# VectorE makes the low part of the fourth unit of each slab in the groups

### What does this kernel compute?

```python
def mixer(u, w_in, ...):
    proj = u @ w_in                                  # (272, 2048) @ (2048, 14368)
    z, xbc, dt_raw, cf_in, gate_raw = jnp.split(proj, [OFF_Z, OFF_XBC, OFF_DT, OFF_CF], axis=-1)
    xbc = jax.nn.silu(causal_dwconv(xbc, ssd_conv_w, ssd_conv_b))
    ...
    y = ssd_chunked(padl(xs), padl(dt), a, padl(bm), padl(cm))[:, pad:]   # state space scan, chunks
    y = gated_rmsnorm(y + ssd_d * xs, z, ssd_norm_w)
    y_ssd = y @ ssd_out
    c = causal_dwconv(c_val * jax.nn.sigmoid(c_gate), cf_dw_w, cf_dw_b)   # 31 taps
    y_cf = jax.nn.silu(layer_norm(c, cf_ln_g, cf_ln_b)) @ cf_out
    return (g_ssd * y_ssd + g_cf * y_cf) @ w_o
```

### Which lines change?

In the slabs of the groups GpSimd leaves out unit 3, and VectorE subtracts it with the same operation, at five places of its order in each group. Units 0 and 2 stay with the accumulating transfers, unit 1 with GpSimd. Slabs outside the groups are as before.

```diff
 BY_DMA = (0, 2)
+BY_DVE = (3,)
...
                     if q in BY_DMA:
                         add_raw(s, q)
-                    else:
+                    elif q not in BY_DVE:
                         low_parts(s, (q,))
...
+            def low_part(s, q):
+                dve.wait_ge(hi_ready, s * UNITS + (q + 1))
+                dve.tensor_tensor(wlo[q][:, :, :], raw[q][:, :, :], f32(whi[q][:, :, :]), ALU.subtract).then_inc(
+                    lo_ready[q], 1)
+
+            def low_parts(s):
+                for q in BY_DVE:
+                    low_part(s, q)
...
+                s = g * 5 + S_GROUP
+                low_parts(s)
                 if not first:
                     norm_glu(g - 1)
...
                 last_taps(0, 5)
                 short_conv(g, 0)
+                low_parts(s + 1)
                 last_taps(5, 13)
                 short_conv(g, 1)
...
                 last.then_inc(seg_ready, 1)
+                low_parts(s + 2)
                 last_taps(13, 19)
...
                                   ALU.mult).then_inc(xtm_ready, 1)
+                low_parts(s + 3)
                 last_taps(19, 24)
...
                     s_ready, 1)
 
+                low_parts(s + 4)
                 dve.wait_ge(y_done, g + 1)
```

### What did one profiled run look like?

One profiled execution on the slowest core, in us unless ns is written; L12 is line 12 of the kernel. 1 busy time (PEld: TensorE's weight loads), 2 busy tenths in 40 slices (PEclk: granted clock), 3 DMA queues, 4 the chain that ended last, 5 costly groups with the idle time before them and its releaser, 6 DMA issues.

```text
span 2569.5 us, 32990 instructions
## 1 busy us (share of the span) xinstructions
PE 2104.4 (82%) x11222; PEld 1504.7 (59%) x11222; DVE 1349.8 (53%) x2197; ACT 784.5 (31%) x1048; POOL 1409.7 (55%) x882
## 2 busy tenths in 40 slices
PE   3999999999699999997288879876777777777776
PEld 2999988999699999997144334422223222222232
DVE  6456766677403222217876556756445444444444
ACT  3566656666336655442110111111101000000000
POOL 2455544555869888785555746554444433433432
PEclk9999999999899999998699999999999999999999
DMA  4889888889345666655899999999999999999997
GB/s 148 215 217 224 208 215 205 218 215 232 109 142 179 189 187 181 221 179 191 326 381 392 412 395 387 410 422 381 421 421 422 422 421 421 422 422 422 422 422 302
DMA packets 295517, 778.48 MB, mean 303 GB/s; under 512 B 18228, under 2 KB 217604, under 8 KB 228868
## 3 DMA queue, kind: packets, MB, share of 16 engines
q0 software_dynamic: 85248, 578.85, 59.7%
q1 hardware_dynamic: 210196, 198.72, 25.4%
HBM read 733.46 MB, written 2.10 MB: 286 GB/s over the span
## 4 chain that ended last, share of the span: by engine, by line
DMA 43%; PE 16%; issue 15%; POOL 12%; DVE 9%; ACT 3%; POOLq 0%; SPq 0%; DVEq 0%; ACTq 0%
DMA mem_b<-in_peer_v,route 19%; POOL wlo L407 10%; DMA gain<-in_peer_u,route 9%; DMA wlo<-raw_all 7%; PE ps L735 6%; DMA raw_all<-in_w_in 5%; PE ps L492 3%; PE ps L494 3%; PE ps L493 3%; ACT wlo L768 1%; DMA mem_a<-in_peer_u,route 1%; ACT whi L766 1%; POOL mem_b L426 1%; DVE gain L1534 1%; DMA mem_a<-in_peer_v,route 1%
## 5 line engine op out<-in xcount | busy, mean ns | idle before, releaser
L735 PE MATMUL ps<-mem_b,rinv 128*128 128x512 f32 x1920 | 908.1, 619 | 328.7 <-DMA mem_b<-in_peer_v,route 238.9
L735 PEld LDWEIGHTS ps<-mem_b,rinv 128*128 128x128 f32 x1920 | 357.2, 195 | 861.3 <-issue 463.2
L407 POOL TENSOR_TENSOR wlo<-raw_all,whi 128x1024 fp32r<-128x1024 f32 x276 | 747.9, 2716 | 198.2 <-ACT whi L766 197.4
L492 PE MATMUL ps<-h_split,whi 128*128 128x272 f32 (+1 forms) x2064 | 609.4, 295 | 40.5 <-DMA wlo<-raw_all 25.1
L494 PE MATMUL ps<-h_split,wlo 128*128 128x272 f32 (+1 forms) x2064 | 594.0, 288 | 0.0
L493 PE MATMUL ps<-h_split,whi 128*128 128x272 f32 (+1 forms) x2064 | 593.0, 287 | 0.0
L426 POOL DMA_INDIRECT mem_b<-in_peer_v,route x248 | 282.5, 1139 | 498.9 <-PE ps L735 415.2
L766 ACT ACTIVATE whi<-raw_all 128x1024 fp32r<-128x1024 f32 x356 | 373.9, 1056 | 503.1 <-PE ps L494 367.9
L492 PEld LDWEIGHTS ps<-h_split,whi 128*128 128x128 f32 x2064 | 395.0, 191 | 59.2 <-issue 31.4
L1534 DVE CUSTOM_DVE_ANT_0 gain<-gain,rows 128x2048 f32<-128x2048 f32 x120 | 280.3, 2336 | 270.0 <-DMA gain<-in_peer_u,route 261.2
L493 PEld LDWEIGHTS ps<-h_split,whi 128*128 128x128 f32 x2064 | 394.6, 191 | 5.2 <-issue 4.8
(11 more groups left out here) (252 smaller groups left out, 2025.5 us busy)
## 6 DMA issues: line engine op xcount, KB each, us to landing
raw_all<-in_w_in SPq DMA_DIRECT2D x196, 512.0 KB, 4.6
wlo<-raw_all POOLq DMA_DIRECT2D x80, 512.0 KB, 5.5
raw_all<-in_w_in SPq DMA_DIRECT2D x64, 256.0 KB, 4.9
raw_all<-in_ssd_out SPq DMA_DIRECT2D x32, 512.0 KB, 3.4
raw_all<-in_cf_out SPq DMA_DIRECT2D x32, 512.0 KB, 3.4
raw_all<-in_w_o SPq DMA_DIRECT2D x32, 512.0 KB, 3.4
raw_all<-in_peer_wq SPq DMA_DIRECT2D x32, 512.0 KB, 13.6
mem_b<-in_peer_v,route POOLq DMA_INDIRECT x248, 15.2
```

Source lines behind the costliest of these rows:

```text
L407: pool.tensor_tensor(wlo[q][:, :, :], raw[q][:, :, :], f32(whi[q][:, :, :]), ALU.subtract).then_inc(lo_ready[q], 1)
L492: pe.matmul(o, w_hi, hi, start=(k == 0), stop=False)
L735: last = pe.matmul(v_bank(tile_v, c), diag[b], vbuf[b][:, c * 512:(c + 1) * 512], start=False, stop=False, skip_group_check=True)
```

### What were the times without the change?

| what | value |
|---|---|
| median of three runs | 2572.49 us |
| the profiled execution | 2571.28 us |
| its span | 2569.5 us |
| busy TensorE, VectorE, ScalarE, GpSimd | 2104.4, 1349.8, 784.5, 1409.7 us |
| from 120 to 500 us (inside the groups): TensorE, VectorE, ScalarE, GpSimd | 355.85, 249.64, 231.66, 197.18 of 380 us |
| the same stretch: granted clock, share of the transfer engines | 0.99, 0.88 |

### What did the forecast say?

TensorE was taken as nearly always busy in the eight groups; a 2.0 us delay less about 1.1 given back leaves 0.9 in a group, 7 in eight, so 2572.5 + 7 gives about 2579 us, range 2568 to 2590.

### Faster or slower?

The edit cost 0.71% of the run time.

The kernel after the change took 2592.23 us (2588.83 to 2592.51 in four runs), the kernel before 2571.73 us beside it (2570.84 to 2578.84, four runs too): a ratio of 1.0071, 95% interval 1.0056 to 1.0086. It is slower, by about 20 us, as forecast in direction. The size is nearly three times the forecast 7 us, and the time lies just above the stated range of 2568 to 2590.

The account below looks back on a forecast made before the run.

Parts of the forecast that it names:

- taking work from GpSimd gives little: Groups: GpSimd's subtractions end none of TensorE's waits themselves, so taking one of four away gives little.
- The price of a subtraction: VectorE, five 128x1024 subtractions in each group: estimated by columns at 1.3 us each, 6.7 us in a group.
- The delay: Fourth slab: VectorE stands still 1.9 us, subtracts 1.3, then runs taps; less 1.18 idle, the state comes 2.0 us later.
- the wait for the gate copy gives back a part: Right behind the y products: about 1.1 of the 2.0 us in a group come back, as this wait has run out.
- the sum: Whole kernel: 0.9 us in a group, 7 us in eight, everything behind the groups unchanged; 2572.5 + 7 gives about 2579.
- strongest counter-argument: GpSimd issues transfers earlier, collides less with VectorE; transfer waits (18 us in eight groups) mostly go: about 2558 us.
- four of the five subtractions: All but slab s + 3: they fall into VectorE's waiting time or finish before TensorE comes to the fourth unit.
- The way to the other side: GpSimd's earlier transfers make the kernel faster, about 2558 us; faster by over 0.3% was given a chance of 0.13.

### Why the time was 20 us longer and not 7

**The main cause** is one of the five subtractions that VectorE was given in each group, the one for the fourth slab. There VectorE waits for a high part that ScalarE has not made yet (0.9 to 3.7 us, 19.9 us in eight groups), subtracts for 1.2 us, and only then runs ten taps of 4 us that used to fill this time. The taps stand ahead of a chain of VectorE's own, from the product of the scores with the causal mask (the score product) to the state of the scan, which TensorE's y products read. With that subtraction put behind the ten taps, and the other four as they were, the kernel took 1.0010 times the time before (0.9985 to 1.0034), where the whole change took 1.0071. With that subtraction alone on VectorE and all others on GpSimd it took 1.0082 (1.0055 to 1.0109).

**That taking work from GpSimd gives little was right for the transfers, and not for VectorE.** GpSimd's busy time fell from 1409.7 to 1298.6 us, and its waits for ScalarE's negated copies rose from 170.4 to 299.7 us (120 to 620 us). TensorE's waits for transfers did not get shorter. But VectorE's own chain from the score product to the state, which GpSimd's subtractions used to lengthen, went from 58.6 to 48.2 us in eight groups; the forecast had nothing for this.

**The price of a subtraction was right within a tenth.** The estimate by columns was 1.3 us, the trace has 1.20 to 1.23 us.

**The delay was right where it starts and too large where it counts.** It was forecast at 2.0 us in a group, up to the state. In one group, the stretch from the last scan operand to the score product went from 5.1 to 7.1 us, and over eight groups from 38.4 to 56.5. Up to the finished state the eight groups grew from 97.0 to 104.8 us only, 1.0 us in a group, because of the shorter end of the chain. TensorE's waits for the state rose by 10.3 us, not 16.

**That the wait for the gate copy gives back a part was right.** Behind the y products TensorE waits for ScalarE's copy of the gate z out of PSUM, and a later state was to shorten that wait. It fell from 8.4 to 1.6 us over the groups (forecast: 9 of 16 us given back), while the wait for the state rose from 4.9 to 15.2. These two alone come to 3.5 us, where the forecast had 7. This also explains, as far as sums of waits can, why standing still costs so little by itself: the two waits together were 13.3 us before, 13.8 (11.1 and 2.7) with a subtraction of one column in that place, and 13.9 (1.3 and 12.6) with the subtraction behind the taps, at 1.0011 and 1.0010 times the time before. A later state only moved the waiting from the gate copy to the state. With the wait and the whole subtraction in that place the gate copy has nothing left to give: 16.8 us, and 19.0 when measured again, at 1.0071 and 1.0052. The two waits are not the whole measure: with the fourth slab back on GpSimd they make 17.0 us (7.4 and 9.6), at 1.0022.

**The step that failed is the sum: beyond the state and the gate copy nothing was taken to change.** Three terms were missing, and they make most of the loss. From the first matmul behind a long wait ahead of the groups to the y products of the last group it is 19.7 us: 10.4 us of waits and 9.3 us of longer matmuls.
- The clock. Before, TensorE waited at most 1.13 us for the state, and the y products behind it, which read the state, took 1.99 to 2.02 us in every group. After, it waited 1.93 to 3.45 us in five groups, and there the same products took 2.73 to 3.70 us. In one of them matmuls started every 0.43 us and no longer every 0.22, at a granted clock of 0.72 over the stretch of 6 us (a mix of 1.2 and 2.4 GHz). The Trainium skill (TensorE: Matmul & The Clock Gate, What's actually happening) says that the gate passes either half or all of the pulses; the doubled spacing of the matmuls agrees. That is 6.0 us, and 6.8 with the whole change measured again. TensorE's busy time for the same matmuls grew by 9.3 us in this pair of traces and by 3.5 in the repeat, so what falls on other matmuls changes from trace to trace. That the waits bring the lower clock is read from their order in time; no run changed the clock alone, and in the repeat one wait of 2.90 us was followed by products at full clock.
- The transfers. The waits of TensorE for accumulating transfers grew by 4.5 us, where the forecast's strongest counter-argument had them mostly go. Which transfers came later, and why, was not taken apart; with the subtraction behind the taps they had grown by 2.3 (25.1 to 27.4).
- The first slab. The forecast had four of the five subtractions fall into time in which VectorE waits anyway, or finish before TensorE comes to the fourth unit. That does not hold in the first group, where VectorE is still building the scan's tables: 4.3 us, once.

With the 3.5 us of the two waits, and less the 1.9 us by which two smaller waits became shorter, the three terms (9.3, 4.5 and 4.3) make 19.7 us. When the fourth slab alone goes back to GpSimd, 1.0022 (1.0001 to 1.0042) is left. The 4.3 us of the first slab are still there, and GpSimd again lengthens the end of VectorE's chain (61.7 us in eight groups); how much of the remainder each makes was not separated.

**The way to the other side did not come.** The counter-argument was that a GpSimd with less to do issues its transfers sooner. In the trace it issues most of them when ScalarE's negated copy is there (59 waits of 299.7 us in sum), and not sooner because it is free. The 2558 us given for this way do not follow from its 18 us: 2572.5 less 18 is 2554.5, and 2579 less 18 is 2561.

### What carries over to other kernels?

Work that an in-order engine takes over costs by its place: read what the engine has to wait for at that place and what it runs there now, and put the waiting operation behind work that doesn't wait; here five operations moved and one of them cost most of it. Read the delay at the end of the chain, not where it starts: what else became shorter there, and which other wait ends right behind it, decide how much arrives. A wait that the bottleneck engine gets is also to be priced by what follows it, since TensorE may run its next products at half clock (6.0 of 19.7 us here). An experiment that takes away the work and keeps the wait must also look at who else the same event starts.

### What was not expected of the hardware?

VectorE and GpSimd collide strongly when both run operations with two inputs in SBUF, and either of them can pay. Before the change the ten taps begin at 477.54 us, GpSimd's subtraction at 479.55:

```profile
...
477.54 3.98 DVE L1161 SCALAR_TENSOR_TENSOR gain<-mem_a,cfw,gain 128x253 f32 x10
...
479.55 4.20 POOL L407 TENSOR_TENSOR wlo<-raw_all,whi 128x1024 fp32r<-128x1024 f32 x1 [2.86 <-ACT whi L766]
...
```

The taps take their 3.98 us and the subtraction 4.20 (2.35 us elsewhere), which puts its end 2.2 us behind the last tap. In the kernel in which VectorE only waits ahead of the taps and GpSimd makes all low parts as before, GpSimd starts first (500.58, the taps at 500.96), and the taps take 8.36 us: the first tap took 2.27 us and a later one 3.03, where the others took 0.47. The kernel became 1.4% slower by that wait and the collision behind it. The Trainium skill (SBUF — State Buffer, Who interferes with whom) says that a VectorE instruction with two SBUF inputs contends with a GpSimd instruction that reads SBUF, over a port pair that is an exclusive lock, and that issue order decides who blocks. The first subtraction of either kernel agrees. The second one of the waiting kernel (504.38) began after the taps had, 0.05 us behind the start of one of them, and yet it took its 2.69 us and that tap 3.03; what decides in such a case no run here shows. No run here changed the operands of the taps to test the lock itself.
